# Index scores with two heads on the two halves of the contraction rows, three passes each

## The edit

The queries' high and low parts become two tensors, each with two heads on the two halves of the partitions. The products are issued for two heads (a pair of units) at a time, each over 64 rows in three passes, with the heads alternating; the product of two low parts is left out. TensorE waits once per pair, for the score of the unit two before the pair's first. The keys' copies are as before. The queries' copies and subtractions go over 128 partitions in half as many instructions.

```diff
-    iq = c.iq_at.put("i_iq", [P, HEADS, T], F32R)
+    iqh = c.iq_at.put("i_iqh", [P, HEADS // 2, T], F32R)
+    iql = c.iq_at.put("i_iql", [P, HEADS // 2, T], F32R)
...
-                for hh in range(2):
-                    r = slice(64 * hh, 64 * hh + 64)
-                    for src, dst in three_banks(ps, r, IQ_BANK(j), iq[r, 2 * j + hh, :]):
-                        act.activation(dst, src, ACT.Copy).then_inc(iq_hi, 1)
+                for src, dst in three_banks(ps, slice(0, P), IQ_BANK(j), iqh[:, j, :]):
+                    act.activation(dst, src, ACT.Copy).then_inc(iq_hi, 1)
...
-            for u, (i, h) in enumerate(units):
+            for first in range(0, len(units), 2):
+                i, h = units[first]
                 r = rows_of(i)
-                if u >= 3:
-                    pe.wait_ge(score_done, u - 2)
+                if first >= 2:
+                    pe.wait_ge(score_done, first - 1)
                 k0 = 0 if i < NP else SEQ
                 for b, n in enumerate(halves(LIM[i])):
-                    for q, keys in enumerate((ikh, ikl)):
-                        last = pe.matmul(ps[0:r, 1 + 2 * (u % 3) + b, 0:n], iq[:, h, tok(i)], keys[:, k0 + b * n:k0 + b * n + n],
-                                         start=(q == 0), stop=(q == 1))
-                last.then_inc(qk_done, 1)
-
-                for v in range(2):
-                    if mkv_at[v] <= u < mkv_at[v] + MKV // 2:
-                        for half in range(2):
-                            mkv_matmul(2 + v, 2 * (u - mkv_at[v]) + half)
+                    for q, (x, keys) in enumerate(((iqh, ikh), (iql, ikh), (iqh, ikl))):
+                        for u in (first, first + 1):
+                            half = slice(64 * (u % 2), 64 * (u % 2) + 64)
+                            last = pe.matmul(ps[0:r, 1 + 2 * (u % 3) + b, 0:n], x[half, h // 2, tok(i)], keys[half, k0 + b * n:k0 + b * n + n],
+                                             start=(q == 0), stop=(q == 2))
+                            if q == 2 and b == len(halves(LIM[i])) - 1:
+                                last.then_inc(qk_done, 1)
+
+                for u in (first, first + 1):
+                    for v in range(2):
+                        if mkv_at[v] <= u < mkv_at[v] + MKV // 2:
+                            for half in range(2):
+                                mkv_matmul(2 + v, 2 * (u - mkv_at[v]) + half)
```

More of the change, by code:

```diff
@@ L475, in _ @@
             for j in range(4):
[L476 to L482, removed]
+                hi = list(three_banks(ps, slice(0, P), IQ_BANK(j), iqh[:, j, :]))
+                lo = list(three_banks(ps, slice(0, P), IQ_BANK(j), iql[:, j, :]))
+                for q in range(2):
+                    dve.wait_ge(iq_hi, 2 * j + q + 1)
+                    dve.tensor_tensor(lo[q][1], hi[q][0], hi[q][1].bitcast(F32), ALU.subtract).then_inc(iq_lo, 1)
             dve.wait_ge(keys_hi, 2)
@@ L509, in _ @@
                 if j >= 2:
-                    pe.wait_ge(iq_lo, 4 * (j - 1))
+                    pe.wait_ge(iq_lo, 2 * (j - 1))
                 gemm_features(c, pe, j, IQ_BANK(j)).then_inc(c.w.used, 1)
@@ L516, in _ @@
             c.w.wait(pe, 4)
-            pe.wait_ge(iq_lo, 12)
+            pe.wait_ge(iq_lo, 6)
             gemm_features(c, pe, 0, IQ_BANK(4), IKW).then_inc(c.w.used, 1)
@@ L540, in _ @@
                 mkv_matmul(1, i)
-            pe.wait_ge(iq_lo, 16)
+            pe.wait_ge(iq_lo, 8)
             for t in range(NT):
```

## The program it belongs to

```python
idx_logits = jnp.einsum('bthe,bse->bths', iq, ik) * (IDX_DIM ** -0.5)   # 8 heads, 64 features
score = jnp.einsum('bth,bths->bts', iw, jax.nn.relu(idx_logits))
score = jnp.where(admissible[None], score, -jnp.inf)                    # chunk-causal
top_score, top_idx = lax.top_k(score, topk)
...
```

## Where the time went without the edit

| | |
|---|---|
| measured time, median of 3 | 1808.7 us |
| profiled execution, span | 1815.0 us |
| TensorE matmul busy | 1637.3 us (90%) |
| VectorE busy | 986.3 us (54%) |
| ScalarE busy | 541.3 us (30%) |
| GpSimd busy | 482.3 us (27%) |
| score products (L557) | 176 matmuls, first start 110.3, last 172.7 us |

### One profiled run, no edit

The page is one execution under the profiler, slowest core; times in us unless marked ns, Lnnn a source line. Parts: engine busy times, 40 slices in busy tenths (PEclk is TensorE's granted clock), DMA queues, the critical chain, the costliest instruction groups (busy, mean ns, idle before and its releaser), DMA issues. The chain is left out here.

```text
span 1815.0 us, 23495 instructions
## 1 busy us (share of the span) xinstructions
PE 1637.3 (90%) x8451; PEld 1405.0 (77%) x8451; DVE 986.3 (54%) x1674; ACT 541.3 (30%) x945; POOL 482.3 (27%) x335
## 2 busy tenths in 40 slices
PE   6988999984587787999899999999999999999996
PEld 5976999863455555878787988888888988888884
DVE  7249999999566555641457334443333334334438
ACT  5356212131355665322354311111111111111112
POOL 5123112035255432311202412212222212112116
PEclk9999999987698989999899999999999999999998
DMA  5123111120100002422204211011111111111106
GB/s 191 55 71 87 47 47 47 64 81 0 30 1 27 27 27 82 150 76 97 95 27 142 89 46 47 24 45 46 46 46 46 35 46 44 37 46 32 38 24 174
DMA packets 88186, 108.13 MB, mean 60 GB/s; under 512 B 6080, under 2 KB 65216, under 8 KB 88128
## 3 DMA queue, kind: packets, MB, share of 16 engines
q1 hardware_dynamic: 88128, 107.35, 19.6%
HBM read 88.05 MB, written 19.28 MB: 59 GB/s over the span
## 5 line engine op out<-in xcount | busy, mean ns | idle before, releaser
L151 POOL TENSOR_TENSOR w_lo_ring<-w_raw_ring,w_hi_ring 128x1024 fp32r<-128x1024 f32 (+1 forms) x97 | 235.2, 2436 | 821.7 <-ACT w_hi_ring L145 821.2
L1834 DVE TENSOR_TENSOR f_y<-f_y,ps 128x512 f32<-128x512 f32 (+1 forms) x288 | 195.7, 685 | 257.6 <-PE ps L196 257.6
L182 PE MATMUL ps<-hth,w_hi_ring 128*128 128x384 f32 (+2 forms) x1176 | 267.1, 330 | 4.3 <-PEq L1518 1.8
L182 PE MATMUL ps<-htl,w_hi_ring 128*128 128x384 f32 (+2 forms) x1176 | 265.9, 329 | 0.0
L182 PE MATMUL ps<-hth,w_lo_ring 128*128 128x384 f32 (+2 forms) x1176 | 265.7, 329 | 0.0
L196 PE MATMUL ps<-w_hi_ring,f_fh 128*128 128x512 f32 (+1 forms) x576 | 226.7, 394 | 18.8 <-DVE f_y L1834 18.8
L196 PE MATMUL ps<-w_hi_ring,f_fl 128*128 128x512 f32 (+1 forms) x576 | 224.8, 390 | 0.0
L196 PE MATMUL ps<-w_lo_ring,f_fh 128*128 128x512 f32 (+1 forms) x576 | 224.5, 390 | 0.0
L182 PEld LDWEIGHTS ps<-hth,w_hi_ring 128*128 128x128 f32 (+1 forms) x1176 | 202.7, 188 | 8.3 <-issue 5.3
L182 PEld LDWEIGHTS ps<-hth,w_lo_ring 128*128 128x128 f32 (+1 forms) x1176 | 202.4, 188 | 0.6
L182 PEld LDWEIGHTS ps<-htl,w_hi_ring 128*128 128x128 f32 (+1 forms) x1176 | 202.1, 188 | 0.6
(11 more groups left out here) (227 smaller groups left out, 2594.4 us busy)
## 6 DMA issues: line engine op xcount, KB each, us to landing
w_raw_ring<-in_w SPq DMA_DIRECT2D x64, 512.0 KB, 3.8
w_raw_ring<-in_w_in SPq DMA_DIRECT2D x24, 512.0 KB, 3.9
n_xin<-in_x_prompt SPq DMA_DIRECT2D x8, 512.0 KB, 5.8
w_raw_ring<-in_w_o SPq DMA_DIRECT2D x8, 512.0 KB, 4.3
oe_x<-in_x_prompt SPq DMA_DIRECT2D x8, 512.0 KB, 4.7
x<-oe_new SPq DMA_DIRECT2D x8, 512.0 KB, 5.1
me_x<-x SPq DMA_DIRECT2D x8, 512.0 KB, 4.2
x<-me_new SPq DMA_DIRECT2D x8, 512.0 KB, 4.9
```

What stands on the lines that cost most here:

```text
L151: pool.tensor_tensor(self.lo[:, slot, 0:width], self.raw[:, g % 2, 0:width], self.hi[:, slot, 0:width].bitcast(F32), ALU.subtract).then_in ...
L182: last = pe.matmul(c.ps[0:width, bank + b, 0:size], part[:, slot, k * width:(k + 1) * width], x[:, k, o:o + size], start=(k == 0 and n == ...
L1834: dve.tensor_tensor(out, out, ps[0:r, u % 2, :], ALU.add).then_inc(y_added, 1)
```

## A guess before measuring

The prediction took the score stage to be bound by each pair's product, relu and score in turn: 19 us, plus most of 12 us for a lower TensorE clock, giving 1836 us, 8 times in 10 between 1823 and 1860.

## Measured

The kernel now needs 2.0% more time.

The changed kernel takes 1845.43 us (median of 4 runs, 1843.25 to 1846.37) against 1809.47 us; the ratio is 1.020, 95% interval 1.0186 to 1.0215. The profiled execution has a span of 1844.7 us.

The account below looks back on a forecast made before the run.

Parts of the forecast that it names:

- The series: Score stage: with three buffers, product, relu and score of a pair's first head follow each other; 19 us lost in all.
- the long tiles: Score stage, twelve pairs with 768 to 1024 columns: the wait once per pair loses about 13 us.
- 512 and 640 columns: Score stage, eight pairs where TensorE was full before: about 0.6 us lost each, 5 us together.
- the others: Score stage, the other eight pairs: perhaps 1 us lost.
- The low clock: Ten long pairs of the score stage: if idle TensorE falls to 1.2 GHz, about 1.2 us each, 12 together, most counted.
- the two halves of the rows run at once: A pair's products with 896 columns: six steps and a tail, 1.37 us; if not, twelve steps add some 21 us instead.
- the ring: Score stage: product, relu and score wait for each other in turn; 3.57 us forecast per 896-column pair, against 2.50 before.
- The fewer copies of the queries: Queries' copies: fewer instructions, but they overlap TensorE's projections, so nothing was counted.
- The sum: Whole kernel: 19 us from waiting in the score stage plus most of 12 us from a lower clock, giving 1836 us.

## Review

### Why the prediction was right

- The change was forecast slower, at 1836 us (1823 to 1860); it took 1845.4. The main cause is the one that was named: the matmuls of two heads wait for the score of the unit two before, and with three PSUM buffers the products, the relu and the score of a pair then run in series. With the old 128-row products and only this issue in pairs, the score stage took 90.95 us, against 62.93 before and 93.15 with the change. With a fourth buffer for the tiles of 896 and 1024 columns and the decode tile, these took 28.8 us, against 45.3 with the change and 26.2 before.
- The series was put at 19 us at full clock. With extra matmuls that kept TensorE at 2.4 GHz the stage was 20.4 us longer than before: 13.3 in the long tiles (13 forecast), 5.8 at 512 and 640 columns (5 forecast), 1.3 in the others (1 forecast). A pair with 896 columns took 3.66 us (3.57 forecast) against 2.50.
- The low clock was put at up to 12 us, of which some 8 were counted. The extra matmuls took 9.8 us off the stage; without them TensorE waited 1.9 to 2.2 us in front of each pair once the products of the memory keys and values were done, the clock fell to 0.50 to 0.59, and an 896-column pair took 4.78 us, 1.12 more. The Trainium skill, page "TensorE: Matmul & The Clock Gate", section "Why this matters for your kernels", says that idle gaps between bursts of matmuls bring the clock down, but it speaks of longer gaps than these. The trace agrees on the effect, 0.50 against 1.00 with the gaps filled, and shows it with gaps of 1.9 to 2.2 us.
- The prediction assumed that the two halves of the rows run at once. They do: at full clock two 64-row matmuls of 448 columns start every 0.20 us, the step of one 128-row matmul before. The Trainium skill, on the same page, section "Part 3: Packing small matmuls — row/col tiling", says that matmuls on different row groups run concurrently; the trace agrees, with the 0.20 us. So the change did give its three steps for two heads in place of four, and at full clock an 896-column pair took 3.66 us in place of the 3.87 of the old products issued in pairs. But where TensorE set the pace the ring cost more: the 512-column tile went from 7.21 to 9.94 us.
- The fewer copies of the queries gained next to nothing, as forecast: ScalarE's and VectorE's busy time each fell by 6 us, and the first score operation started at 111.4 us against 111.7, in second traces at 112.1 against 112.7.
- The sum came to 27 us; the medians differ by 36.0 and, measured again, 39.2. Of the 9 to 12 us that it missed, some 3 lie in the score stage, which got 30.2 us longer. The other 6 to 10 lie behind the stage, where the prediction counted nothing, so that part is covered by the width of its range and not by its reasoning. There both kernels vary by themselves with TensorE's clock. One stretch, the memory attention, took 105.6 us at clock 0.98 and 110.6 at 0.92 in two traces of the unchanged kernel. The mean clocks of the timed runs hint that the longer case is more frequent with the change; if so, how the change brings it about stays open.

### What to carry to other kernels

Before grouping units to fill TensorE better, count the buffers: a group of two needs four buffers if the next group is to be produced while this one is consumed, and with three the product, its clean-up and its reduction become one chain. Price such a change by the length of that chain per group against the slowest engine's time per group before, not by TensorE's passes. Then ask what the new gaps do to TensorE's clock; here they added half of the chain's loss again (9.8 on 20.4 us).

### What the runs showed of the hardware

- TensorE can be busy without a gap and still be granted only 1.2 GHz: with 64-row matmuls of one head at a time, mixed with 128-row ones, it was at 0.50 from 119 to 190 us with 22.00 of 22.00 and 25.00 of 25.00 us busy, and the kernel took 1859.8 us. At 193 to 203 us such matmuls ran at 1.00. The clock came back at 192.3 us, behind the last 128-row matmul (183.4 us), where products of two heads overlapped; which of the two is the reason wasn't tried.
- Changing between 64-row and 128-row matmuls costs a little each time: in that run the step behind a 512-column matmul was 0.55 us where the form changed and 0.43 where it didn't (both at 1.2 GHz), and the first step of the new form 0.59.
- Useless matmuls in TensorE's gaps made the kernel faster by holding the clock at 1.00: the score stage took 83.3 us in place of 93.2. The median fell by 16 us (1829.6 against 1845.4), but 6 of these lie outside the stage and are not shown to come from it.
